# A streaming encoder on eight cores: half units moved, dt*A arrays on GpSimd, rows transposed in bf16

## The chip, the cores and the metric

The kernel runs on the 8 cores of one Trainium2 chip, each core on its own stream: no core waits for another. The metric is the device time of the slowest core in microseconds (us), the median over several executions. TensorE is PE in the rows, VectorE DVE, ScalarE ACT, GpSimd POOL; SP is a queue that only issues transfers. Each engine runs its own list of instructions strictly in order and waits for others by semaphores.

## The reference

Each core computes one layer of a hybrid encoder for 4096 new frames of 1024 channels, and 64 frames of a running stream:

```python
proj = einsum('bld,de->ble', x, w_in)          # z | x, B, C | dt | q | k, v
xbc  = silu(causal depthwise conv, width 4, of x, B, C)
dt   = softplus(dt_raw + dt_bias);  a = -exp(a_log)
y    = ssd_scan(xs, dt, a, B, C, state)        # h_t = exp(dt_t a) h_{t-1} + dt_t x_t B_t^T, y_t = h_t C_t
y    = gated_rms_norm(y + d_skip * xs, z, w)   # 8 heads x 64, 2 groups
o    = band attention with ALiBi and sinks     # 8 query heads, 2 KV heads, window 128
h    = layer_norm(alpha * x + [y ; o] @ w_out, ln1_g, ln1_b)
out  = layer_norm(alpha * h + (silu(h @ w_gate) * (h @ w_up)) @ w_down, ln2_g, ln2_b)
```

Outputs are `out` for both streams and the final states (convolution, SSD, K and V).

## The kernel before

**Tiles.** The 4096 frames are eight tiles of 512, each four blocks of 128 rows; tile 0 is the 64 sample frames, done along with tile 1. LAST is 8. Two sets of row buffers `hb` alternate from tile to tile; x, the mixer's sum, h and the output use the same rows in place.

**One order for all engines.** Lines 344 to 433 build a list ORDER of items (stage, tile, index). Each engine's program goes through that list and issues its own part of an item, after waits for semaphores. So the place of an item in ORDER is its place in the queue of every engine that has a part in it.

One round of ORDER, for tile t with the feed-forward part of tile t-1, is in three stretches:

- *Projections of t* (z, q, k, v, dt, x), with side items strewn between them by `interleave`: the end of the mixer of t-1 (`ob` 2, `oa` 3, `os` 3, `ob` 3), the second normalisation of t-2 (`la`: VectorE statistics and GpSimd 1/sqrt; `lb`: ScalarE normalises, GpSimd does the affine and stores y), and `ht`: TensorE transposes the normalised f32 rows of t-1, one column chunk of 128 for four blocks per item (L995), and ScalarE (even chunks, L1238) or VectorE (odd, L1518) evicts it with the scale g and the shift b of the first norm into `hT`. `ha`, behind them, is GpSimd's affine of the same rows in place (L633, L635), which only the later residual needs.
- *Gate and up products of t-1* (`gu`, 11 items, L1016) with the convolution of t (`cv`, `cs`) between them on VectorE and ScalarE.
- *Mixer of t* with the down projection of t-1 strewn in as filler for TensorE: `dn` items, each a half unit of 11 matmuls (L1048); 32 of them for a tile, 40 for tile 1. `before_stage` says how many halves stand ahead of each `dtb`, `ya`, `oa`, `pv` and `mt`.

**The mixer.** `mixer_slots` lays the blocks out as a pipeline over slots. For block b: `L` (VectorE L1411; in tiles 0 and 1 GpSimd L694) multiplies the triangle by dt*A, 128x1024; `sc` scores, `fa` transposes of x and B and the products of B and C, `seg` the segment sums from L, `pv` attention values, `MT` decay times B*C; one slot later `ya` the output of the scan, `bb` gate and squares (GpSimd: `rms`, `rrs`), `st` the state, `gn` the gated norm, `mt` transposes of both mixers' outputs into `mix`; two slots later `oa` the output product and `os` the statistics; three slots later `ob`, normalisation on ScalarE. The items of the last two slots are `left` and go to the next round. After the mixer come the transposes `xt` of the next tile's x.

**PSUM.** The eight banks are claimed in TensorE's order. `two` rotates over the pairs 2, 4, 6: each claim waits until the pair claimed three calls before is emptied. `dn` uses banks 0 and 1, `dense` banks 0 to 3, `ht` banks 4 to 7, `gu` all eight in turn.

## Time and profile before

| | |
|---|---|
| median of 3 runs | 1674.29 us (1669.86, 1674.29, 1687.13) |
| profiled execution | 1676.31 us |
| its span, slowest core | 1674.7 us |
| spans of all cores | 1656.5 to 1674.8 us, granted clock 0.964 to 0.979 |
| TensorE, VectorE, ScalarE, GpSimd busy | 1551.9, 1030.0, 618.9, 495.4 us |

The span is that of the slowest core, from its first instruction to its last; the profiled execution's own time is 1.6 us longer. Busy time is the union over an engine's instructions, and matmuls overlap one another, so an instruction's duration is more than its distance to the next. A wait is put down to the instruction whose end released it.

### The profile page before, as it was taken

What the parts mean: (1) busy time and instruction counts of PE and PEld (TensorE: products, weight loads), DVE (VectorE), ACT (ScalarE), POOL (GpSimd) and SP (SyncE); (2) the same over time, 40 slices, a digit from 0 to 9 for tenths busy, and PEclk for the clock granted to TensorE, in tenths of its full rate; (3) what the DMA queues carried; (4) which work ended last, traced back from release to release, by engine and by line L of the source; (5) the groups of instructions that cost most, each with busy time, mean ns of one, the idle gap of its engine ahead of it and who ended that gap; (6) DMA issues with size and microseconds to landing.
All of it is one profiled execution on the core that took longest, in us unless ns stands there. A gap on an engine that the chain in (4) does not pass through costs nothing.

```text
span 1674.7 us, 32331 instructions; the slowest of 8 cores (1656.5 to 1674.8 us)
## 1 busy us (share of the span) xinstructions
PE 1551.9 (93%) x11048; PEld 961.8 (57%) x11048; DVE 1030.0 (62%) x1598; ACT 618.9 (37%) x1104; POOL 495.4 (30%) x512
## 2 busy tenths in 40 slices
PE   6778999799999999999999999999998999997996
PEld 4544555576447754576447754576447754575455
DVE  3768374575657667586647667586647657485214
ACT  3535332344334443344334443344334443344110
POOL 1123042123900164013801174012800164013803
PEclk9867799899999999999999999999999999998999
DMA  9999379854664354633564354633664445522643
GB/s 200 220 199 128 77 162 212 162 136 125 206 199 106 113 164 152 170 108 115 189 199 109 109 161 154 170 109 103 200 198 94 116 140 166 168 72 81 201 127 112
DMA packets 70834, 248.25 MB, mean 148 GB/s; under 512 B 8912, under 2 KB 9936, under 8 KB 70198
## 3 DMA queue, kind: packets, MB, share of 16 engines
q1 hardware_dynamic: 56528, 196.86, 38.8%
q0 software_dynamic: 13856, 48.79, 16.5%
q8 instruction: 95, 1.56, 0.4%
q14 instruction: 61, 0.50, 0.1%
q10 hardware_dynamic: 294, 0.54, 0.1%
HBM read 245.17 MB, written 39.87 MB: 170 GB/s over the span
## 4 chain that ended last, share of the span: by engine, by line
PE 83%; DVE 7%; issue 4%; DMA 2%; ACT 2%; POOL 1%; DVEq 0%; SPq 0%; ACTq 0%; POOLq 0%
PE bank L1016 36%; PE bank L1048 16%; PE bank L821 7%; PE bank L986 7%; PE bank L808 3%; PE bank L995 2%; PE bank L914 1%; DVE sb_l L1292 1%; PE bank L837 1%; DMA sb_slot<-wp 1%; PE bank L936 1%; PE bank L788 1%; DVE sb_F L1368 1%; PE bank L850 1%; DMA sb_hb<-x 1%
## 5 line engine op out<-in xcount | busy, mean ns | idle before, releaser
L1016 PE MATMUL bank<-sb_hT,sb_slot 128*128 128x512 bf16 x2816 | 614.5, 381 | 3.0 <-DVE sb_hT L1518 2.1
L1016 PEld LDWEIGHTS bank<-sb_hT,sb_slot 128*128 128x128 bf16 x2816 | 275.4, 98 | 335.6 <-issue 15.4
L1048 PE MATMUL bank<-sb_slot,sb_act 128*128 128x256 bf16 x2816 | 334.0, 275 | 15.3 <-DMA sb_slot<-wp 7.6
L1048 PEld LDWEIGHTS bank<-sb_slot,sb_act 128*128 128x128 bf16 x2816 | 273.3, 99 | 54.2 <-issue 21.7
L1539 DVE TENSOR_TENSOR sb_act<-sb_sgf,bank 128x512 bf16<-128x512 f32 x176 | 118.2, 684 | 263.6 <-PE bank L1016 251.3
L1368 DVE SCALAR_TENSOR_TENSOR sb_F<-sb_pre,sb_cf,sb_F 128x512 f32<-128x512 bf16 x192 | 246.6, 1284 | 16.6 <-ACT sb_F L1149 2.7
L1251 ACT ACTIVATE sb_sgf<-bank 128x512 f32<-128x512 f32 x176 | 105.0, 597 | 409.7 <-PE bank L1016 368.1
L821 PE MATMUL bank<-sb_xT,sb_slot 128*128 128x512 bf16 x704 | 159.5, 384 | 0.0
L633 POOL TENSOR_TENSOR sb_hb<-sb_hb,sb_cf 128x1024 f32<-128x1024 f32 x61 | 152.2, 2495 | 20.4 <-ACT sb_hb L1262 19.8
L635 POOL TENSOR_TENSOR sb_hb<-sb_hb,sb_cf 128x1024 f32<-128x1024 f32 x61 | 151.6, 2485 | 9.1 <-POOL sb_hb L633 0.4
L986 PE MATMUL bank<-sb_wout,sb_mix 128*128 128x512 bf16 x528 | 123.1, 388 | 2.5 <-DVE sb_sgf L1453 2.4
L700 POOL TENSOR_SCALAR sb_rms<-sb_rss 128x2 f32<-128x2 f32 x33 | 6.3, 190 | 385.8 <-ACT sb_gn L1223 385.8
L625 POOL TENSOR_SCALAR sb_l<-sb_l 128x1 f32<-128x1 f32 x66 | 16.0, 242 | 346.5 <-DVE sb_l L1294 345.3
L821 PEld LDWEIGHTS bank<-sb_xT,sb_slot 128*128 128x128 bf16 x704 | 69.4, 99 | 80.7 <-issue 9.1
L1554 DVE SCALAR_TENSOR_TENSOR sb_hb<-sb_hb,bank 128x256 f32<-128x256 f32 x128 | 52.7, 415 | 65.0 <-PE bank L1048 64.8
L1509 DVE SCALAR_TENSOR_TENSOR sb_hb<-sb_hb,bank 128x1024 f32<-128x1024 f32 x32 | 39.1, 1221 | 79.3 <-PE bank L986 79.3
L986 PEld LDWEIGHTS bank<-sb_wout,sb_mix 128*128 128x128 bf16 x528 | 51.8, 99 | 61.9 <-issue 14.1
L1292 DVE BATCH_NORM_STATS2 sb_l<-sb_hb 128x6 f32<-128x512 f32 x128 | 81.8, 681 | 2.4 <-issue 1.5
L651 POOL DMA_DIRECT2D sb_hT<-x x28 | 15.2, 557 | 221.9 <-PE bank L1016 221.9
L1229 ACT COPY sb_mix<-bank 128x1024 bf16<-128x1024 bf16 x33 | 33.4, 1012 | 99.4 <-PE bank L977 99.2
L808 PE MATMUL bank<-sb_slot,sb_xT 128*128 128x256 bf16 x512 | 60.2, 280 | 2.6 <-ACT sb_mix L1229 1.3
L1234 ACT ACTIVATE sb_hb<-sb_hb,sb_l 128x1024 f32<-128x1024 f32 x32 | 39.7, 1240 | 50.6 <-POOL sb_l L629 50.6
(257 smaller groups left out, 1902.0 us busy)
## 6 DMA issues: line engine op xcount, KB each, us to landing
sb_slot<-wscr SPq DMA_DIRECT2D x287, 512.0 KB, 4.7
sb_hb<-x SPq DMA_DIRECT2D x32, 512.0 KB, 9.8
y<-sb_hb POOLq DMA_DIRECT2D x32, 512.0 KB, 4.3
sb_slot<-wp POOLq DMA_DIRECT2D x25, 512.0 KB, 10.6
wscr<-sb_slot SPq DMA_DIRECT2D x25, 512.0 KB, 10.3
sb_slot<-wscr SPq DMA_DIRECT2D x28, 384.0 KB, 6.6
sb_hT<-x POOLq DMA_DIRECT2D x28, 256.0 KB, 9.5
wscr<-wp POOLq DMA_DIRECT2D x14, 512.0 KB, 13.2
```

The costliest lines, as they stand in the source:

```text
L633: e.tensor_tensor(out=dst[:], in0=dst[:], in1=cfc(gcol, 1024), op=ALU.mult).then_inc(mine, 1)
L635: e.tensor_tensor(out=dst[:], in0=dst[:], in1=cfc(bcol, 1024), op=ALU.add).then_inc(mine, 1)
L808: m = e.matmul(pt[:, (bb - b) * 256:(bb - b + 1) * 256], x_of(t, kc, bb), sl[:, kc, :], start=kc == 0, stop=kc == 7)
L821: m = e.matmul(pt[:, 0:T], sl[:, kc, cols(cc)], xT[:, kc, :] if t else xT_s[:, kc, :], start=kc == 0, stop=kc == 7)
L986: m = e.matmul(bank(k + dh), mix[par][:, kc, :], wout[:, kc, dh * 512:(dh + 1) * 512], start=kc == 0, stop=kc == 7)
L1016: m = e.matmul(pt, sl[:, kc, cols(jj)], hT[:, kc, :], start=kc == 0, stop=kc == 7)
L1048: m = e.matmul(pt[:, 0:256], act_b[:, f, cols(b)], w_, start=f == 0, stop=f == 21)
L1251: e.activation(out=sg[jj], in_=bank(BK[("gu", t, j, 0)]), func=AF.Silu).then_inc(EV[("gu", t, j, 0)][0], 1)
L1292: e.bn_stats(out=s["st"][:, hh * 6:(hh + 1) * 6], in_=src[:, hh * 512:(hh + 1) * 512]).then_inc(mine, 1)
L1368: e.scalar_tensor_tensor(out=acc[a][:, 0:T], in0=pre_of(t)[:, i, k:k + T], scalar=cf[:, CW + i * 4 + k:CW + i * 4 + k + 1], in1=acc[a][:, ...
L1539: e.tensor_tensor(out=act_b[:, j, :], in0=sg[jj], in1=bank(BK[("gu", t, j, 1)]), op=ALU.mult).then_inc(EV[("gu", t, j, 1)][0], 1)
L1554: e.scalar_tensor_tensor(out=h, in0=h, scalar=ALPHA, in1=bank(BK[("dn", t, u)])[0:p1, 0:256], op0=ALU.mult, op1=ALU.add).then_inc(EV[("dn" ...
```

## The change

- `cast_rows(t)` is true for tiles 2 to 7. For these the first norm's affine on GpSimd (`ha`) comes first: for blocks 0 and 1 within the mixer, right after `ob`, for blocks 2 and 3 in the next projections. A new item `hc` has ScalarE copy the rows as bf16 into `hrow`, which is the memory of `UPP` (the convolution's output, free by then). `ht` has four items instead of eight, each with eight bf16 transposes, evicted by plain copies. All stand before the last projection; every side item of the projections has a fixed place (`with_proj`).
- `L` of blocks 1 to 3 of tiles 2 to 8 is made by GpSimd, that of block 0 stays on VectorE.
- Half units: the two ahead of `fa` of block 0 and the one ahead of `pv` of blocks 1 to 3 go; there is one after `fa` 0, one ahead of `seg` 0, two ahead of `pv` 0 and `ya` 0 each, one more ahead of `seg` 1; one of the last stands between the x transposes.
- The first half waits for gate unit 10 and only the second for the last one. Bank counters are set anew at `sc` of block 0 and at the first `gu`. The two memsets of the attention matrices go from `halo` to `cv` 4.

The diff, with the lines of context cut:

```diff
@@ -198,6 +198,12 @@
+        hrow = UPP[:].rearrange("p a b -> p (a b)").rearrange("p (b c) -> p b c", b=4)
+        def cast_rows(t):
+            return 1 < t < LAST
...
@@ -351,21 +357,36 @@
                     side.insert(min(len(side), 2 * n + 1), ("la", u, b))
-            if t > 1:
+            proj = first_projections() if t == 1 else projections(t) if t < NT else []
+            if cast_rows(t - 1):
+                u, late = t - 1, norm2(t - 2)
+                with_proj = {("z", t, 0): [("ob", u, 2), ("ha", u, 2)], ("z", t, 1): [("oa", u, 3)],
+                             ("q", t, 0): [("os", u, 3), ("la",) + late[0]],
+                             ("q", t, 1): [("ob", u, 3), ("ha", u, 3), ("la",) + late[1]],
+                             ("k", t, 0): [("la",) + late[2], ("hc", u, 0)],
+                             ("v", t, 0): [("la",) + p for p in late[3:]] + [("hc", u, 1)],
+                             ("x", t, 0): [("hc", u, 2), ("lb",) + late[0]], ("x", t, 1): [("lb",) + late[1]],
+                             ("x", t, 2): [("hc", u, 3)] + [("ht", u, c) for c in range(4)],
+                             ("x", t, 3): [("lb",) + p for p in late[2:]]}
+                side = []
+            elif t > 1:
                 side += hts[:4] + lbs[:1] + hts[4:6] + lbs[1:2] + hts[6:] + lbs[2:] if t < NT else hts + lbs
-                if t > 2:
+                if t > 2 and not cast_rows(t - 1):
                     side += [("ha", t - 1, b) for b in range(4)]
-            proj = first_projections() if t == 1 else projections(t) if t < NT else []
             else:
-                ORDER += interleave(proj[:-1], side, 1) + proj[-1:] if proj else side
+                if cast_rows(t - 1):
+                    for item in proj:
+                        ORDER += [item] + with_proj.get(item, [])
+                else:
+                    ORDER += interleave(proj[:-1], side, 1) + proj[-1:] if proj else side
...
@@ -381,7 +402,8 @@
             dn = [("dn", t - 1, u) for u in range(8 * nd(t - 1))] if t > 1 else []
-            before_stage = {"dtb": 3, "ya": 1, "oa": 1, "pv": 1, "mt": 3}
+            before_stage = {"dtb": 3, "ya": 1, "oa": 1, "mt": 3}
+            before_item = {("seg", t, 0): 1, ("pv", t, 0): 2, ("ya", t, 0): 2, ("seg", t, 1): 1}
...
@@ -389,6 +411,9 @@
                 main = [first, ("dta", t, 0), ("dtb", t, 0)] + main
+                if cast_rows(t):
+                    for b in range(2):
+                        main.insert(main.index(("ob", t, b)) + 1, ("ha", t, b))
...
@@ -411,17 +436,17 @@
                 for item in main:
-                    n = before_stage.get(item[0], 0)
+                    n = before_item.get(item, before_stage.get(item[0], 0))
                     queue = queue[n:]
-                    if item[0] == "L" and item[2] == 0:
+                    if item == ("fa", t, 0):
+                        ORDER += queue[:1]
+                        queue = queue[1:]
+                    if item == ("seg", t, 1) and queue:
                         queue = queue[2:]
-                    if item == ("seg", t, 1) and queue:
-                        ORDER += queue[:2]
-                        queue = queue[2:]
-                ORDER += interleave(queue[:-2], xts) + queue[-2:] if len(queue) > 2 else xts + queue
+                ORDER += xts[:2] + queue[:1] + xts[2:] + queue[1:]
...
@@ -685,12 +710,12 @@
                         e.dma_start(out=vp_d[:, :], in_=kvtok[:, 128:256]).then_inc(d_tok, 16)
-                elif st == "L" and t < 2:
+                elif st == "L" and (t < 2 or i):
                         e.wait_ge(pe_seg, gb)
-                    e.wait_ge(dve_dtA, no("dta", 1))
+                    e.wait_ge(dve_dtA, no("dta", max(t, 1)))
...
@@ -707,7 +732,10 @@
                 elif st == "ha":
-                    e.wait_ge(*((pe_ht, no("ht", t, 7)) if t else (pe_hts, 1)))
+                    if cast_rows(t):
+                        e.wait_ge(act_n1, no("ob", t, i))
+                    else:
+                        e.wait_ge(*((pe_ht, no("ht", t, 7)) if t else (pe_hts, 1)))
...
@@ -885,6 +913,8 @@
                             e.wait_ge(act_ab, 6)
+                    if t > 1 and i == 0:
+                        rot["pair"] = 2
...
@@ -928,7 +958,7 @@
                 elif st == "seg":
-                    e.wait_ge(*((dve_L, no("L", t, i) - 5) if t > 1 else (pool_L, gb + 1)))
+                    e.wait_ge(*((pool_L, gb + 1 - max(t - 1, 0)) if t < 2 or i else (dve_L, t - 1)))
...
@@ -987,12 +1017,20 @@
                 elif st == "ht":
-                    if i == 0:
-                        e.wait_ge(act_n1, no("ob", t, 3))
                     pt = bank(claim([4 + rot["ht"] % 4], ("ht", t, i)))
-                    for b in range(4):
-                        m = e.transpose(pt[:, cols(b)], hb[t % 2][b][:, cols(i)], ident_f)
+                    if cast_rows(t):
+                        if i == 0:
+                            e.wait_ge(act_hc, 4 * (t - 1))
+                        for c in range(2):
+                            for b in range(4):
+                                m = e.transpose(pt.bitcast(BF16)[:, cols(4 * c + b)], hrow[:, b, cols(2 * i + c)],
+                                                ident_b)
+                    else:
+                        if i == 0:
+                            e.wait_ge(act_n1, no("ob", t, 3))
+                        for b in range(4):
+                            m = e.transpose(pt[:, cols(b)], hb[t % 2][b][:, cols(i)], ident_f)
...
@@ -1002,7 +1040,8 @@
                     if i == 0:
-                        for c in (6, 7):
+                        rot["gu"] = 4
+                        for c in (2, 3) if cast_rows(t) else (6, 7):
...
@@ -1032,6 +1071,8 @@
                     if i == 0:
+                        e.wait_ge(*EV[("gu", t, 10, 1)])
+                    if i == 1:
...
@@ -1233,6 +1274,14 @@
                                  scale=s["rstd"]).then_inc(act_n1, 1)
+                elif st == "hc":
+                    e.wait_ge(pe_ya, g0(t) + 4)
+                    e.wait_ge(pool_h, HN[(t, i)])
+                    e.copy(out=hrow[:, i, :], in_=hb[t % 2][i][:]).then_inc(act_hc, 1)
+                elif st == "ht" and i % 2 == 0 and cast_rows(t):
+                    e.wait_ge(pe_ht, no("ht", t, i))
+                    e.copy(out=hT[:, 2 * i:2 * i + 2, :].rearrange("p c t -> p (c t)"),
+                           in_=bank(BK[("ht", t, i)]).bitcast(BF16)).then_inc(EV[("ht", t, i)][0], 1)
...
@@ -1361,6 +1410,11 @@
                     n, a = 3 * (no("cv", t, i) - 1), (no("cv", t, i) - 1) % 2
+                    if t > 1 and i == 4:
+                        e.wait_ge(pe_gu, 4 * no("gu", t - 1, 0) - 3)
+                        for ps, x in ((slice(0, 64), 1), (slice(64, 128), 2)):
+                            e.memset(xT[ps, 0:4, :].rearrange("p a b -> p (a b)").rearrange(
+                                "p (r x q) -> p r x q", x=4, q=64)[:, :, x, :], 0.0).then_inc(dve_zero, 1)
...
@@ -1369,11 +1423,6 @@
                 elif st == "halo":
-                    if t > 1:
-                        e.wait_ge(pe_gu, 4 * no("gu", t - 1, 0) - 3)
-                        for ps, x in ((slice(0, 64), 1), (slice(64, 128), 2)):
-                            e.memset(xT[ps, 0:4, :].rearrange("p a b -> p (a b)").rearrange(
-                                "p (r x q) -> p r x q", x=4, q=64)[:, :, x, :], 0.0).then_inc(dve_zero, 1)
...
@@ -1404,10 +1453,9 @@
                     e.nop().then_inc(dve_cum, 1)
-                elif st == "L" and t > 1:
-                    e.wait_ge(dve_dtA, no("dta", max(t, 1)))
-                    if gb:
-                        e.wait_ge(pe_seg, gb)
+                elif st == "L" and t > 1 and i == 0:
+                    e.wait_ge(dve_dtA, no("dta", t))
+                    e.wait_ge(pe_seg, gb)
...
@@ -1513,6 +1561,10 @@
                     l1n[0] += 3
+                elif st == "ht" and i % 2 == 1 and cast_rows(t):
+                    e.wait_ge(pe_ht, no("ht", t, i))
+                    e.tensor_copy(out=hT[:, 2 * i:2 * i + 2, :].rearrange("p c t -> p (c t)"),
+                                  in_=bank(BK[("ht", t, i)]).bitcast(BF16)).then_inc(EV[("ht", t, i)][0], 1)
                     e.tensor_scalar(out=hT[:, i, :], in0=bank(BK[("ht", t, i)]), scalar1=cf[:, G1C + i:G1C + i + 1],
```

## Rows read from the trace of the kernel before

**Rows 1.** The page: its head, and busy us, share and instructions of engines.
```profile
span 1674.7 us, 32331 instructions; the slowest of 8 cores (1656.5 to 1674.8 us)
...
PE 1551.9 (93%) x11048; PEld 961.8 (57%) x11048; DVE 1030.0 (62%) x1598; ACT 618.9 (37%) x1104; POOL 495.4 (30%) x512
```

**Rows 2.** Waits of PE: line, waited for: us in total, times, longest.
```profile
PE bank L995 <- ACT sb_hb L1234: 16.1, 8, 7.5
...
PE bank L943 <- DVE sb_pre L1442: 7.6, 7, 1.1
PE bank L936 <- DVE sb_sgf L1453: 7.3, 8, 1.0
...
PE bank L914 <- DVE sb_xT L1434: 5.7, 7, 0.9
...
PE bank L1048 <- DVE sb_act L1539: 5.1, 5, 1.5
PE bank L788 <- ACT sb_mix L1229: 4.7, 5, 1.0
...
PE bank L894 <- DVE sb_act L1539: 2.2, 2, 1.1
...
PE bank L1016 <- DVE sb_pre L1360: 0.9, 1, 0.9
...
PE bank L808 <- DVE sb_hb L1554: 0.7, 1, 0.7
```

**Rows 3.** Timeline of PE, tile 4: start us, us, operation, xcount [idle before].
```profile
691.42 3.76 PE L1048 MATMUL bank<-sb_slot,sb_act 128*128 128x256 bf16 x33 [0.89 <-DVE sb_act L1539]
695.02 0.31 PE L875 MATMUL bank<-sb_dtA,sb_cf 128*128 128x32 f32 x2
...
738.52 0.82 PE L936 MATMUL bank<-sb_L,sb_mst_r 128*128 128x512 f32 x2
...
758.85 0.61 PE L788 MATMUL bank<-sb_idb,sb_hT 128*128 128x128 bf16 x8 [0.31 <-issue]
759.29 2.57 PE L1048 MATMUL bank<-sb_slot,sb_act 128*128 128x256 bf16 x22
...
791.18 0.60 PE L995 MATMUL bank<-sb_cf,sb_hb 128*128 128x128 f32 x4
791.62 10.52 PE L821 MATMUL bank<-sb_xT,sb_slot 128*128 128x512 bf16 x48
```

**Rows 4.** Timeline of VectorE, tile 4 (the same columns).
```profile
694.33 0.19 DVE L1393 TENSOR_TENSOR sb_dtA<-sb_dtall,sb_Ab 128x32 f32<-128x32 f32 x1 [0.20 <-DVEq L1392]
...
720.53 0.68 DVE L1459 TENSOR_TENSOR sb_S<-sb_S,sb_edt 128x512 f32<-128x512 f32 x1
...
732.06 1.22 DVE L1411 TENSOR_TENSOR sb_L<-sb_cf,sb_dtA 128x1024 fp32r<-128x1024 f32 x1
...
739.05 1.22 DVE L1509 SCALAR_TENSOR_TENSOR sb_hb<-sb_hb,bank 128x1024 f32<-128x1024 f32 x1 [0.45 <-PE bank L986]
```

**Rows 5.** Timeline of VectorE in tile 1, and of GpSimd beside it.
```profile
131.94 2.09 DVE L1459 TENSOR_TENSOR sb_S<-sb_S,sb_edt 128x512 f32<-128x512 f32 x1
...
131.55 1.92 POOL L694 TENSOR_TENSOR sb_L<-sb_cf,sb_dtA 128x1024 fp32r<-128x1024 f32 x1
```

**Rows 6.** Timeline of both engines, 814 to 817.4 us.
```profile
814.24 2.63 POOL L635 TENSOR_TENSOR sb_hb<-sb_hb,sb_cf 128x1024 f32<-128x1024 f32 x1
...
814.76 2.66 DVE L1368 SCALAR_TENSOR_TENSOR sb_F<-sb_pre,sb_cf,sb_F 128x512 f32<-128x512 bf16 x1
...
816.82 2.82 POOL L633 TENSOR_TENSOR sb_hb<-sb_hb,sb_cf 128x1024 f32<-128x1024 f32 x1
```

**Rows 7.** Timeline of GpSimd, tile 4.
```profile
779.05 0.22 POOL L625 TENSOR_SCALAR sb_l<-sb_l 128x1 f32<-128x1 f32 x1 [2.32 <-DVE sb_l L1294]
...
787.46 2.36 POOL L633 TENSOR_TENSOR sb_hb<-sb_hb,sb_cf 128x1024 f32<-128x1024 f32 x1 [2.47 <-ACT sb_hb L1262]
```

**Rows 8.** Timeline of ScalarE, tile 4.
```profile
780.53 1.24 ACT L1234 ACTIVATE sb_hb<-sb_hb,sb_l 128x1024 f32<-128x1024 f32 x1 [1.77 <-POOL sb_l L629]
```

More of the change, by code:

```diff
@@ L257, in build @@
             "pe_dn", "pe_ini", "pe_gus", "pe_hts"))
-        act_ab, act_tap, act_silu, act_dt, act_edt, act_sb, act_sq, act_n1, act_n2, act_kvo = map(sem, (
-            "act_ab", "act_tap", "act_silu", "act_dt", "act_edt", "act_sb", "act_sq", "act_n1", "act_n2", "act_kvo"))
+        act_ab, act_tap, act_silu, act_dt, act_edt, act_sb, act_sq, act_n1, act_n2, act_kvo, act_hc = map(sem, (
+            "act_ab", "act_tap", "act_silu", "act_dt", "act_edt", "act_sb", "act_sq", "act_n1", "act_n2", "act_kvo", "act_hc"))
         dve_init, dve_kvh, dve_hal, dve_halo, dve_cv, dve_dt, dve_dtA, dve_cum, dve_L, dve_xdt, dve_xdte, dve_MT = map(
```

## The prediction, made before the result was known

> **What bounds the kernel now.** The page's busy table comes first: TensorE is busy 1551.9 of 1674.7 us, VectorE 1030.0, GpSimd 495.4 [rows 1]. So time can come off in three ways only: shorter TensorE work, closed TensorE gaps, or gaps at the two ends. The table of TensorE's waits then shows that the gaps of the middle tiles are few and the same in every tile [rows 2]: seven waits of about 1.08 us for the first transpose of the normalised rows (the eighth, 7.5 us, is behind tile 8 and is not touched), seven of 1.1 for `ya` of block 0 behind `MT` (L943 behind L1442), eight of 1.0 for `seg` of block 1 (L936), seven of 0.8 for `pv` of block 0 (L914), five of about 0.9 for the first down-projection half (L1048), five of 0.94 for a transpose of x behind `mix` (L788). All other stretches of TensorE in a middle tile are without a gap over 0.3 us. Their shares of time are small, but TensorE's queue is in order, so each is paid in full.
>
> The timeline of VectorE in the mixer is the second reading. In the steady blocks it idles only about 1 us of 14.3, so it is nearly as full as TensorE there. Anything that delays VectorE by over some tenths of a us comes out as a TensorE gap.
>
> **The change, part by part**, for one tile. A half unit (11 matmuls) takes 1.20 us: three run from 691.42 to 695.02 [rows 3].
>
> 1. *Half units to block 0.* The first half now waits for gate unit 10 only, the second for the last: one half covers the 0.89 us. The three halves then end about 1.06 us (the wait, and the issue with it) before 695.02, at 693.96, but dtA is written at 694.33 + 0.19 = 694.52 and seen by TensorE about 0.1 later [rows 4], so 0.6 us of a new wait stands there. From `fa` to `pv` of block 0 four halves stand where one stood, from `pv` to `ya` two where one stood (before `ya`), and one stands ahead of `seg` of block 1 where none stood. Each adds 1.20 or more against waits of 0.79, 1.08 and 0.96: all three go. The down-projection half between the x transposes covers 0.94 + 0.31. Removed: 0.89 + 0.79 + 1.08 + 0.96 + 0.94 + 0.31 = 4.97 us.
>
> 2. *What the halves leave bare.* `pv` of blocks 1 to 3 has no half ahead of it any more. For blocks 2 and 3 its PSUM pair is the one of `oa`, which VectorE must empty first: 1.22 us from about 0.5 us after `seg` starts [rows 3, 4]. `seg` and `st` take 0.66 and about 0.23. So `pv` can come 0.89 after `seg` starts and gets its banks at about 1.65 to 1.75: a new wait of 0.7 to 0.9 each. I take 0.7, since VectorE has lost an L and may be there sooner. For block 1 the pair is that of the scores, and the halves ahead of it cover that.
>
> 3. *L of blocks 1 to 3 on GpSimd.* VectorE loses 3 x 1.22 us [rows 4], GpSimd gains 3 x 1.92 [rows 5]. This is not free. In tile 1 the L of GpSimd ran from 131.55 to 133.47, and VectorE's product with two SBUF inputs, begun at 131.94, took 2.09 us instead of the 0.68 of tile 4 [rows 4, 5]: it ended 0.56 after the GpSimd instruction. The same is seen with the affine of the rows on GpSimd beside the convolution: the VectorE instruction of 814.76 lasted 2.66, to 0.55 past the end of L635 [rows 6]. VectorE instructions with one input in PSUM were not held up there. In the mixer `S`, `xdte`, `bb`, `gn` and `MT` have two SBUF inputs. On GpSimd's queue L of block 2 stands right behind the `rrs` of block 0, exactly when `gn` of block 0 is due: 1.8 us for VectorE, of which the three halves ahead of `mt` leave a TensorE wait of 0.95. L of block 3 stands behind the statistics of block 0's rows and catches `S` by about 0.4.
>
> The Trainium skill ("SBUF — State Buffer", section "Who interferes with whom") says the lock is held for the whole instruction and the other side fully blocks. For a GpSimd instruction that waits on VectorE the rows show less: 2.63 and 2.82 instead of 2.36, so 0.27 to 0.46 for an instruction of 0.68 [rows 6, 7]. By the page GpSimd's affines would end up to 0.3 us later for each meeting, some 0.5 us more a tile at `mt` of block 3, and the sum would be 3 us higher over six tiles.
>
> 4. *Affine rows inside the mixer (`ha` of blocks 0 and 1, tiles 2 to 7).* Each is two GpSimd instructions of 2.36 us [rows 7], one pair right after L of block 3, the other in the last slot. The first pair runs beside `ya` of block 2 and `fa` of block 3. Going through VectorE's queue in order with the durations of the rows, `xdte` loses about 0.8 and `bb` about 1.6; the eviction of `oa` stands behind `bb` in the queue, so `pv` of block 3 waits about 2.3 instead of the 0.7 above, and `seg` of block 3 waits 0.6 for its banks. The second pair holds up `bb` of block 3 (2.1) and, on GpSimd itself, the `rrs` of block 3 (1.0); behind the three halves that leaves 1.1 at `mt` of block 3. GpSimd instructions per mixer: 3 L and 4 affines, 15.2 us, of which I have VectorE or its supply held up for 7.7.
>
> New waits of a mixer: 0.6 + 0.95 + 0.7 + 0.6 + 2.3 + 1.1 = 6.25. Against 4.97 removed that is 1.3 us worse, six times: +7.7. In tile 8 (no `ha`, no x transposes) 3.72 go and 0.6 + 0.95 + 0.7 + 0.7 come: -0.8.
>
> 5. *Transposes in bf16.* Four f32 transposes take 0.44 us (791.18 to 791.62) and eight in bf16 the same (758.85 to 759.29) [rows 3]. So 32 cost 3.57 before (read over the tile's four groups) and 1.78 after: 1.79 saved. The 1.08 wait goes, as they now stand ahead of the last projection. What they need instead: the rows of block 3 are normalised at 781.77 (780.53 + 1.24) [rows 8] after the statistics of 779.05 [rows 7]; then GpSimd's affine, about 5 us, to 786.9; then ScalarE's cast, which no row shows. Its bounds are 0 and the 1.24 of ScalarE's f32 pass over 1024 columns [rows 8]; I take 1.2 as the same size. The last three x pieces take 10.4 us from 791.62, 3.45 each [rows 3]; TensorE, without 3.57 us of transposes and the 1.08, ends the third piece at 802.0 - 3.45 - 3.57 - 1.08 = 793.9. The cast stands behind the eviction of that piece's first half (about 793.0), so it ends at 794.2: a wait of 0.4. Evictions are 4 instead of 8, and the last projection's 3.5 us cover them. Saved: 1.79 + 1.08 - 0.4 = 2.5 us, for the projections of tiles 3 to 8: -14.8. Fewer affines are left beside the convolution, but no TensorE wait stands there, so this brings nothing.
>
> 6. *Bank counters set anew and memsets moved.* The waits L894, L1016 and L808 behind late evictions [rows 2] go: 2.2 + 0.9 + 0.7, -3.8. The two memsets leave the stretch before dtA, where VectorE idles anyway: 0. Loads on SP's queue wait for the same uses; the halves of one weight piece still lie further apart than the 4.7 us that section 6 of the page gives for a load: 0. Bounds of both: 0 to 1 us either way.
>
> Sum: 7.7 - 0.8 - 14.8 - 3.8 = -11.7 us. The profiled execution took 1676.3 us (span 1674.7 and 1.6 around it), so 1664.6; the median of the runs shown, 1674.3, is 2.0 lower, so 1662.5 is the forecast for the median.
>
> **The rivals.** *A: the meetings are absorbed.* VectorE has 3.66 us less work per tile, and a few tenths of shift let its instructions slip past GpSimd's. Then only 0.6 + 0.7 + 0.7 of waits are new: 4.25 less in six tiles and 0.95 in tile 8, 26.5 together, 1636. For it: VectorE's instructions on PSUM, about two thirds of its mixer work, are free. Against it: `rrs` and the next L stand side by side in one queue.
> *B: the rows come late.* The cast of block 3 also stands behind two other ScalarE passes over rows, whose statistics now wait behind the affine on GpSimd. If those come 2.5 to 3 us later than I read, the first transpose waits about as much and part 5 brings nothing: +16, 1678. For it: the chain from `oa` to the cast goes over four engines. Against it: 5 us of slack at the affine's end.
> *C: slower.* Every one of the seven GpSimd instructions of a mixer is met from its start by VectorE, and VectorE is the bound of slots 2 to 4. Then VectorE is held for 15.2 instead of 7.7 us: 7.5 more in six tiles, +45, 1707. It decides against the change from about 12.4 us held per tile (7.7 + 28/6), where 1691 is reached. For it: the convolution's rows, where nearly each VectorE instruction was held for a whole GpSimd one. Against it: GpSimd waits for `ob` and `os` between its instructions.
>
> **How the numbers follow.** A measurement of this kernel can tell about 1% from no change. Forecast 0.45 (its own range 1652 to 1674), A 0.30, B 0.17, C 0.08. The predicted time is the forecast's, 1662.5. The range goes from A's 1636 to 1682, past B and the upper bounds of parts 2 to 4; only C and the far end of A are left out. Faster by over 1% means under 1657.5: all of A and a third of the forecast, 0.46. Slower by over 1% is C and a trace of B, 0.10. The rest, 0.44, is within 1%.
>
> **What would show it.** In the profile after: L943, L936 and L788 gone from TensorE's waits, L914 there with waits of 0.7 and over 2 us for blocks 2 and 3, a wait of `mt` (L975) behind `gn`, a small one of L875 behind dtA; `S`, `gn` and `bb` on VectorE with longer means than before; transposes with 0.055 us each. If TensorE waits nowhere for `oa`'s eviction over 1 us, part 4 is wrong and A holds; if the transposes wait over 2 us, B.

## The result, and the profile after

The changed kernel is slower: the ratio to the kernel before is 1.0174, 95% interval 1.0145 to 1.0203. The forecast was 0.7% faster (1662.5 us, range 1636 to 1682), and the profiled execution took 1688.2 us. Whichever kernel runs, the cores of a die are sometimes granted a lower clock, and the ratios leave out executions in which this is strong. In a weaker form it is in the profile of before: its slowest core had a granted clock of 0.964, and its best cores (0.977 to 0.979) took 1656.5 to 1663.5 us. After, all cores are at 0.970 to 0.974 and take 1680.5 to 1687.1. So like is compared with like at about 1661 against 1683 us: +22 us, 1.3%.

The page of the changed kernel (core 1), with the busy times that answer to [rows 1]:

```profile
span 1686.6 us, 32339 instructions; the slowest of 8 cores (1680.5 to 1687.1 us)
...
PE 1539.1 (91%) x11048; PEld 946.3 (56%) x11048; DVE 972.8 (58%) x1565; ACT 635.6 (38%) x1116; POOL 520.6 (31%) x533
```

TensorE did the same 11048 matmuls, and on like cores is busy as long as before (1533.9 us on core 1 before, 1536.8 on core 5 after): the loss is mostly idle TensorE. (Two things of opposite sign hide in the busy time: the bf16 transposes are shorter, and at a lower clock the same matmuls last longer.) VectorE lost 57 us of busy time, GpSimd gained 25. TensorE's waits, to be held against [rows 2] (core 2, the slowest; waited for, us in total, times, longest):

```profile
PE bank L1005 <- DVE sb_gn L1533: 15.2, 15, 2.5
PE bank L944 <- DVE sb_hb L1557: 14.3, 15, 1.1
PE bank L966 <- DVE sb_xT L1482: 13.5, 6, 3.9
...
PE bank L1089 <- DVE sb_hb L1606: 8.1, 15, 0.9
PE bank L1027 <- ACT sb_up L1280: 5.9, 6, 1.7
...
PE bank L903 <- DVE sb_dtA L1442: 5.2, 7, 2.0
```

L943, L936, L788 and the wait of the half units for the last gate product [rows 2] are gone, as forecast. In their place stand `mt` behind `gn` (L1005), `pv` behind the eviction of `oa` (L944 behind L1557), `seg` behind `xsD` (L966), and three smaller ones: the half unit behind L1606, the bf16 transposes behind the cast (L1027), and the wait for dtA (L903), of which 3.7 us stood there before.

Where the time went is seen when each core's execution is cut at three points per tile: the first score matmul, the first z product, the first gate product. Medians over eight cores, tiles 3 to 7, from stretches at the full clock (TensorE timelines and the granted clock of each stretch):

```
us per tile          mixer   projections   gate and up   clock drops per core, us lost at most
before               71.8    40.3          76.0          0          0
changed              75.5    39.2          76.0          3 to 5     8.5 to 13.6
e1_ha_out            71.5    39.2          76.0          0 or 1     0 to 1.7
e2_L_dve             74.8    39.2          76.0          4 to 7     10.2 to 17.0
e3_both              71.1    39.2          76.0          0          0
e4_halves            75.5    39.2          76.0          3 to 5     5.1 to 8.5
e6_ha_L_halves       70.7    39.2          76.0          0          0
e8_nocast_Ldve       71.1    40.2          76.0          0          0
e10_mixed            69.5    39.2          76.0          0          0
e14_dtb4             70.0    39.2          76.0          4          6.8 to 8.5
e9_fill              78.5    39.2          76.0          5 or 6     8.5 to 11.9
e11_fill2            75.6    39.2          76.0          0 or 1     0 to 1.7
d1_read              75.7    39.2          76.0          2 to 5     5.1 to 10.2
d2_write             72.4    39.2          76.0          0          0
```

The mixer is 3.7 us longer per tile and the projections of most tiles 1.1 shorter. The medians of kernels with drops rest on the mixers that had none: 5 of 40 in e2_L_dve, 13 to 16 of 40 in the others. The last columns count the stretches in which the granted clock was 0.5 (1.2 GHz) instead of 1.0 (2.4 GHz), from 20 us into the mixer of tile 2 to 50 us into that of tile 8; each is 3.4 or 6.8 us long and costs at most half of that. Before there is none between these bounds in any of the eight cores. (Outside them, at the start of tile 2's mixer and in the last stretch, every kernel has some.)

Stage by stage the difference comes out. Six mixers at 3.7 are 22.2 us. The projections of tiles 3 to 8 give back 5.4: 0.5, 1.1, 1.1, 2.2 and 1.1, while those of tile 8 are 0.6 longer. The gate and up products of tiles 6 and 7 went from 77.3 to 76.0 us each, 2.6 together. With 8.5 for the clock, as on four of the cores, that is 22.7 us, against the 22 measured.

### The profile page after: what moved, and what is told of

It reads as the page before. It is cut to its first block, busy times and chain, and to the rows that moved or that the text cites. A ratio compares the mean times of both kernels' runs of the same rounds, so it can differ in the third digit from the quotient of the medians.

```text
span 1686.6 us, 32339 instructions; the slowest of 8 cores (1680.5 to 1687.1 us)
## 1 busy us (share of the span) xinstructions
PE 1539.1 (91%) x11048; PEld 946.3 (56%) x11048; DVE 972.8 (58%) x1565; ACT 635.6 (38%) x1116; POOL 520.6 (31%) x533
## 4 chain that ended last, share of the span: by engine, by line
PE 71%; DVE 13%; issue 7%; ACT 3%; DMA 2%; POOL 2%; DVEq 0%; SPq 0%; ACTq 0%; POOLq 0%
PE bank L1055 36%; PE bank L1089 11%; PE bank L1016 5%; PE bank L849 5%; PE bank L836 4%; DVE sb_l L1341 3%; PE bank L944 1%; DVE sb_hb L1557 1%; PE bank L816 1%; DVE sb_gn L1533 1%; DMA sb_slot<-wp 1%; DVE sb_F L1526 1%; DVE sb_uq L1379 1%; PE bank L1027 1%; DMA sb_hb<-x 1%
## 5 line engine op out<-in xcount | busy, mean ns | idle before, releaser
L1089 PE MATMUL bank<-sb_slot,sb_act 128*128 128x256 bf16 x2816 | 342.2, 278 | 15.1 <-DVE sb_hb L1606 8.2
L1422 DVE SCALAR_TENSOR_TENSOR sb_F<-sb_pre,sb_cf,sb_F 128x512 f32<-128x512 bf16 x192 | 197.1, 1026 | 16.3 <-ACT sb_F L1190 1.9
L658 POOL TENSOR_TENSOR sb_hb<-sb_hb,sb_cf 128x1024 f32<-128x1024 f32 x61 | 144.2, 2364 | 91.4 <-ACT sb_hb L1275 72.0
L660 POOL TENSOR_TENSOR sb_hb<-sb_hb,sb_cf 128x1024 f32<-128x1024 f32 x61 | 150.3, 2463 | 8.8
L1016 PE MATMUL bank<-sb_wout,sb_mix 128*128 128x512 bf16 x528 | 119.3, 379 | 2.9 <-DVE sb_sgf L1501 2.9
L719 POOL TENSOR_TENSOR sb_L<-sb_cf,sb_dtA 128x1024 fp32r<-128x1024 f32 x26 | 50.0, 1924 | 138.3 <-PE bank L966 116.1
L1606 DVE SCALAR_TENSOR_TENSOR sb_hb<-sb_hb,bank 128x256 f32<-128x256 f32 x128 | 51.5, 415 | 59.5 <-PE bank L1089 59.5
L1016 PEld LDWEIGHTS bank<-sb_wout,sb_mix 128*128 128x128 bf16 x528 | 51.4, 98 | 58.9 <-issue 3.6
L1557 DVE SCALAR_TENSOR_TENSOR sb_hb<-sb_hb,bank 128x1024 f32<-128x1024 f32 x32 | 38.9, 1215 | 74.0 <-PE bank L1016 74.0
L836 PE MATMUL bank<-sb_slot,sb_xT 128*128 128x256 bf16 x512 | 58.1, 274 | 3.0 <-ACT sb_mix L1270 1.3
```

The source lines that it names most:

```text
L658: e.tensor_tensor(out=dst[:], in0=dst[:], in1=cfc(gcol, 1024), op=ALU.mult).then_inc(mine, 1)
L660: e.tensor_tensor(out=dst[:], in0=dst[:], in1=cfc(bcol, 1024), op=ALU.add).then_inc(mine, 1)
L836: m = e.matmul(pt[:, (bb - b) * 256:(bb - b + 1) * 256], x_of(t, kc, bb), sl[:, kc, :], start=kc == 0, stop=kc == 7)
L1016: m = e.matmul(bank(k + dh), mix[par][:, kc, :], wout[:, kc, dh * 512:(dh + 1) * 512], start=kc == 0, stop=kc == 7)
L1089: m = e.matmul(pt[:, 0:256], act_b[:, f, cols(b)], w_, start=f == 0, stop=f == 21)
L1422: e.scalar_tensor_tensor(out=acc[a][:, 0:T], in0=pre_of(t)[:, i, k:k + T], scalar=cf[:, CW + i * 4 + k:CW + i * 4 + k + 1], in1=acc[a][:, ...
```

## How the mixer loses time

The slot of block 3 in tile 4 of the changed kernel, and the one behind it (core 2; start us, us, operation). GpSimd first, then VectorE, then TensorE:

```profile
731.76 1.90 POOL L719 TENSOR_TENSOR sb_L<-sb_cf,sb_dtA 128x1024 fp32r<-128x1024 f32 x1
733.61 2.36 POOL L658 TENSOR_TENSOR sb_hb<-sb_hb,sb_cf 128x1024 f32<-128x1024 f32 x1
736.12 2.62 POOL L660 TENSOR_TENSOR sb_hb<-sb_hb,sb_cf 128x1024 f32<-128x1024 f32 x1
...
750.76 2.40 POOL L658 TENSOR_TENSOR sb_hb<-sb_hb,sb_cf 128x1024 f32<-128x1024 f32 x1 [1.48 <-ACT sb_hb L1275]
753.31 2.64 POOL L660 TENSOR_TENSOR sb_hb<-sb_hb,sb_cf 128x1024 f32<-128x1024 f32 x1
...
756.38 0.70 POOL L728 TENSOR_TENSOR sb_rrs<-sb_rms,sb_cf 128x2 f32<-128x2 f32 x1
```

```profile
734.24 2.29 DVE L1507 TENSOR_TENSOR sb_S<-sb_S,sb_edt 128x512 f32<-128x512 f32 x1
...
737.63 1.65 DVE L1479 TENSOR_TENSOR sb_xT<-sb_xdt,sb_edt 128x512 bf16<-128x512 bf16 x1 [0.17 <-DVE sb_xdt L1473]
739.21 0.68 DVE L1482 TENSOR_TENSOR sb_xT<-bank,sb_cf 128x512 bf16<-128x512 bf16 x1
...
740.74 1.21 DVE L1557 SCALAR_TENSOR_TENSOR sb_hb<-sb_hb,bank 128x1024 f32<-128x1024 f32 x1
...
750.87 2.84 DVE L1526 TENSOR_TENSOR sb_F<-sb_sgf,sb_uz 128x512 f32<-128x512 f32 x1
```

```profile
740.13 0.70 PE L966 MATMUL bank<-sb_L,sb_mst_r 128*128 128x512 f32 x2 [1.87 <-DVE sb_xT L1482]
...
742.19 0.65 PE L944 MATMUL bank<-sb_Vt,sb_xT 128*128 128x65 bf16 x16 [1.12 <-DVE sb_hb L1557]
...
758.76 0.38 PE L1005 MATMUL bank<-sb_idb,sb_gn 128*128 128x128 bf16 x4 [1.52 <-DVE sb_gn L1533]
```

`S` (L1507) starts at 734.24, beside the first affine, and takes 2.29 us instead of 0.68; it ends 0.56 after that affine. `xdte` (L1479) meets the second: 1.65 instead of 0.69. So `xsD` (L1482) is ready at 739.89 only, and `seg`, which takes over its banks, waits 1.87 us. In the slot after it `bb` (L1526) meets the other pair of affines and takes 2.84, and `rrs` (L728) stands behind that pair in GpSimd's queue, hence 1.52 at `mt`. The prediction's part 4 has this mechanism, but not each meeting: it had `S` lose 0.4, `xdte` 0.8 and `bb` of this slot 1.6, and `S` lost 1.61, `xdte` 0.96 and `bb` nothing. It had `seg` at 0.6 and `pv` at 2.3, measured 1.87 and 1.12; that the sums are so near, 2.9 and 2.99, is in part luck.

What it did not have is in the stretches of 4 us on the same core (us; busy us of PE, PEld, DVE, ACT and POOL; behind them the granted clock). The first row is of before, core 5:

```profile
734.00:742.00 8.00, 8.00 (x69) 5.45 (x68) 6.94 (x13) 5.30 (x11) 1.05 (x3) 1.00 0.01 3
```

```profile
738.00:742.00 4.00, 1.20 (x6) 0.41 (x4) 4.00 (x6) 1.80 (x7) 0.93 (x2) 1.00 0.02 4
...
758.00:762.00 4.00, 3.11 (x32) 2.42 (x33) 3.26 (x8) 1.93 (x2) 1.07 (x3) 0.82 0.01 2
762.00:766.00 4.00, 4.00 (x36) 3.40 (x35) 0.93 (x2) 1.01 (x1) 0.00 (x0) 0.75 0.00 0
```

Before, TensorE was busy 8.00 of the 8 us from 734 to 742. Now it is busy 1.20 of 4.00 at 738, 3.11 at 758, and then its clock falls: 0.82 and 0.75 are the means of stretches that are partly at 0.5. In the mixers of core 5 the same is seen from tile to tile (tiles 4 and 5; above them tile 4 of before, core 1):

```profile
678.70:750.50 71.80, 66.66 (x657) 53.45 (x656) 55.60 (x101) 31.52 (x64) 9.77 (x21) 1.00 0.32 91
```

```profile
686.30:761.80 75.50, 67.61 (x657) 53.10 (x655) 56.87 (x96) 31.46 (x64) 24.49 (x28) 1.00 0.30 86
877.00:955.00 78.00, 70.44 (x657) 54.68 (x656) 58.28 (x96) 31.47 (x64) 24.43 (x28) 0.96 0.29 83
```

75.5 us at a clock of 1.00, 78.0 at 0.96, with the same instructions: 2.5 us for a drop of 6.8, less than half of it.

## The experiments

**e1_ha_out: the affines out of the mixer.**

```diff
-                if cast_rows(t):
-                    for b in range(2):
-                        main.insert(main.index(("ob", t, b)) + 1, ("ha", t, b))
-                with_proj = {("z", t, 0): [("ob", u, 2), ("ha", u, 2)], ...
+                with_proj = {("z", t, 0): [("ha", u, 0), ("ha", u, 1), ("ob", u, 2), ("ha", u, 2)], ...
```

> The changed kernel with one edit: the affines of the rows of blocks 0 and 1 (ha) leave the mixer and stand at the head of the next tile's projections. Theory M (port meetings): the affines hold up VectorE in slots 3 and 4; the waits of seg of block 3 (1.87 us), of mt of block 3 (1.5) and part of the pv of block 3 go, about 3.5 us in each of tiles 2 to 7, and with the long gap the drops of TensorE's clock in the mixer go too (3 to 5 per core, half of 3.4 or 6.8 us each, some 8 to 12 us together): 25 to 30 us less than the changed kernel, slightly under the kernel before, ratio 0.99 to 1.00. Rival H (bare halves): the waits come from the half units taken from pv; then the time hardly moves, ratio 1.01 to 1.02. Rival Q (queue order in the projections): GpSimd, with 20 us of affines there, makes the cast of block 3 late and the transposes wait over 2 us.

Ratio 0.994 (0.9919 to 0.9962), spans 1648.1 to 1653.2. The mixer is at 71.5, the clock at 0.977 to 0.980, and the projections do not get longer. That is not because nothing meets there. Most of VectorE's work beside the affines has one input in SBUF, or reads PSUM, and keeps its length, but short copies within SBUF are held up (core 5, start of the projections of tile 4):

```profile
561.39 2.35 POOL L655 TENSOR_TENSOR sb_hb<-sb_hb,sb_cf 128x1024 f32<-128x1024 f32 x1
```

```profile
561.41 2.37 DVE L1356 COPY sb_ks<-sb_ks 64x64 bf16<-64x64 bf16 x1
...
563.90 0.17 DVE L1356 COPY sb_ks<-sb_ks 64x64 bf16<-64x64 bf16 x1
...
570.69 1.22 DVE L1554 SCALAR_TENSOR_TENSOR sb_hb<-sb_hb,bank 128x1024 f32<-128x1024 f32 x1 [4.33 <-PE bank L1013]
```

The same copy takes 2.37 us beside an affine and, for the other group of heads, 0.17 at the seam of two, and VectorE then idles 4.33 us: no TensorE wait hangs on it. The kernel takes 32 us less than the changed one by the spans of like cores, from the place of four GpSimd instructions per tile. Theory M holds, H and Q fall.

**e2_L_dve and e3_both: L on VectorE.**

```diff
-                elif st == "L" and (t < 2 or i):      # GpSimd
+                elif st == "L" and t < 2:
-                elif st == "L" and t > 1 and i == 0:  # VectorE
+                elif st == "L" and t > 1:
```

> The changed kernel with one edit: L of blocks 1 to 3 is made by VectorE again. Theory M: the wait of mt of block 0 behind gn (0.6) goes, and the 1.6 that S loses in slot 3, but VectorE gets 1.22 us of work per block back ahead of the stages it delays, and the affines still meet it: 0 to 10 us less than the changed kernel, ratio 1.00 to 1.02. Rival L (L is the cause): the mixer falls back to its 72 us and the clock drops go, ratio 0.99 or less.

> The changed kernel with both edits: affines of blocks 0 and 1 in the projections, L on VectorE. What is left of the change is the half units, the bf16 transposes with fixed places, and the banks and memsets. Theory M: no GpSimd instruction over 1 us in the mixer, so no meetings; the mixer takes 71 to 73 us, the projections keep their 1.2 us gain: ratio 0.985 to 1.00. Rival H: with the halves taken from pv and VectorE fuller by L, the waits of pv for the eviction of oa grow to over 1.5 us for blocks 2 and 3 and the time stays above the kernel before, ratio over 1.00.

e2: ratio 1.0145 (1.0121 to 1.0169), mixer 74.8, 4 to 7 drops; its spans, 1679.7 to 1687.5, are those of the changed kernel, as the added drops take back what the mixer gained. e3: 0.9928 (0.9906 to 0.9949), mixer 71.1, no drop. With the affines in the mixer, L makes 0.7 us per tile; without them 0.4. Each time VectorE is better off with 1.22 us of its own work than with 1.9 us of GpSimd's to meet. L on GpSimd is not the cause of the loss, but it brings nothing either.

**e4_halves and e6_ha_L_halves: the half units as before**, with the rest of the changed kernel, and with the rest of e3_both.

```diff
-            before_stage = {"dtb": 3, "ya": 1, "oa": 1, "mt": 3}
-            before_item = {("seg", t, 0): 1, ("pv", t, 0): 2, ("ya", t, 0): 2, ("seg", t, 1): 1}
+            before_stage = {"dtb": 3, "ya": 1, "oa": 1, "pv": 1, "mt": 3}
+            before_item = {}
-                    if item == ("fa", t, 0):
-                        ORDER += queue[:1]
+                    if item[0] == "L" and item[2] == 0:
+                        ORDER += queue[:2]
```

> The changed kernel with the half units dealt out as before (two behind L of block 0, one ahead of each pv, none more ahead of seg, pv and ya of block 0); only the one between the x transposes stays. Theory M: the meetings stay, the halves only move waits: pv's 0.95 and 1.12 go, but 0.8 to 1.1 at pv, ya and seg of the first blocks come back; ratio 1.01 to 1.02, as the changed kernel. Rival H: the change's halves are the cause, and the ratio falls to 0.99 to 1.00.

> e3_both with the half units dealt out as before (only the one between the x transposes stays). It prices the moved halves by themselves, with no GpSimd work in the mixer. By the prediction's part 1 and 2 the moves take away 0.79 + 1.08 + 0.96 of waits per tile and leave 0.6 and two of 0.7, so this kernel is 2 us slower or up to 6 us faster than e3_both; the waits of pv (14 us) and of the half behind it (7.8) in e3_both speak for faster by 5 to 8.

e4: ratio 1.0097 (1.0078 to 1.0115). Its mixer is as long as the changed one at full clock (75.5), but the idle time lies elsewhere and each drop is shorter: 5.1 to 8.5 us lost instead of 8.5 to 13.6. e6: ratio 0.9966, with an interval from 0.9875 to 1.0058 that says nothing by itself; the stages at full clock do: mixer 70.7 against e3's 71.1 over 40 mixers. So the moved halves cost 0.4 us per tile against halves left alone. The reason is the bare `pv`. In e3_both (tile 3, TensorE):

```profile
526.84 0.65 PE L941 MATMUL bank<-sb_Vt,sb_xT 128*128 128x65 bf16 x16 [0.95 <-DVE sb_hb L1554]
...
532.83 1.36 PE L1086 MATMUL bank<-sb_slot,sb_act 128*128 128x256 bf16 x11 [0.86 <-DVE sb_hb L1603]
...
542.04 0.65 PE L941 MATMUL bank<-sb_Vt,sb_xT 128*128 128x65 bf16 x16 [0.95 <-DVE sb_hb L1554]
```

0.95 us at each `pv` of blocks 2 and 3, a little over the prediction's 0.7 to 0.9, and 0.86 at the half unit ahead of the next `ya`, whose PSUM bank VectorE empties late (L1603). That third wait was not in the sum; in e10_mixed, where the halves stand ahead of `pv` again, it is gone with the other two.

**e10_mixed and e14_dtb4: other places for the halves**, on e3_both.

```diff
-            before_item = {("seg", t, 0): 1, ("pv", t, 0): 2, ("ya", t, 0): 2, ("seg", t, 1): 1}
+            before_item = {("seg", t, 0): 1, ("pv", t, 0): 2, ("ya", t, 0): 2, ("seg", t, 1): 1,
+                           ("pv", t, 2): 1, ("pv", t, 3): 1}
-                    if item == ("fa", t, 0):
-                        ORDER += queue[:1]            # and one half instead of two behind seg of block 1
```

e14_dtb4 has `"dtb": 4` besides and none behind `seg` of block 1.

> e3_both (affines in the projections, L on VectorE) with other half units: one ahead of pv of blocks 2 and 3 again, taken from behind fa of block 0 and from the two behind seg of block 1. Part 2 of the prediction said that bare pv costs 0.7 to 0.9 us each. Theory: the waits of pv (14 us in all in e3_both) and those of the half behind them (7.8) go for the most part and nothing of like size comes: 8 to 15 us less than e3_both. Rival: VectorE is the bound there, and the waits move to mt and seg; within 3 us of e3_both.

> e10_mixed, the fastest so far, with one half unit moved from behind seg of block 1 to ahead of the dt step, where TensorE waits 0.8 us in each tile for dtA and 1.3 us ahead of ya of block 0. If the chain dtA, L, seg, decay, MT, ya is fixed in length, one more half within it fills 1.2 of the 2.1 us: 6 to 9 us less than e10_mixed in seven tiles. If the half only pushes the chain back (it stands ahead of the dt step by 0.4 us more than the wait), 0 to 4 us less.

e10: ratio 0.9862 (0.9848 to 0.9877), spans 1634.0 to 1640.7; it beats both kernels, and e3_both by 8 us (spans) to 10 us (medians). Its mixer takes 69.5 us. The waits of `pv` are gone and a wait of 1.29 at `st` of block 0 has come, the state's product, which now lies one half unit earlier against VectorE (TensorE, tile 3):

```profile
495.32 0.38 PE L897 MATMUL bank<-sb_dtA,sb_cf 128*128 128x32 f32 x2 [0.54 <-DVE sb_dtA L1436]
...
498.54 0.70 PE L960 MATMUL bank<-sb_L,sb_mst_r 128*128 128x512 f32 x2 [0.43 <-DVE sb_L L1453]
...
511.05 0.38 PE L984 MATMUL bank<-sb_xT,sb_Btok 128*128 128x256 bf16 x2 [1.29 <-DVE sb_xT L1476]
```

e14 was to fill the 0.54 at the `dt` step. Its ratio, 1.0034 (0.998 to 1.0088), holds long stretches of lower clock at both ends of the execution, so the stages decide: mixer 70.0 at full clock, against 69.5, and four clock drops per core, of which e10 has none. With no half between `seg` of block 1 and `st` of block 0 the wait for `xdte` grows from 1.29 to 2.54 (TensorE, core 3, tile 3):

```profile
509.53 0.38 PE L983 MATMUL bank<-sb_xT,sb_Btok 128*128 128x256 bf16 x2 [2.54 <-DVE sb_xT L1475]
```

The half was taken from the longer wait to fill the shorter. Both of its expectations are missed: it is slower.

**e8_nocast_Ldve: no bf16 transposes**, on e2's L and with the old place of the affines.

```diff
         def cast_rows(t):
-            return 1 < t < LAST
+            return False
```

> e3_both without its part 5: the rows are transposed in f32 behind the normalisation again, eight items with scale and shift in the eviction, affines after them, side items strewn in as before. This prices the bf16 transposes with their fixed places. By the prediction (2.5 us a tile for six tiles) it is 15 us over e3_both; by the traces of before and after, in which the projections went from 40.3 to 39.2 us, it is 6 to 8 us over.

Ratio 1.005 (0.9985 to 1.0116), too wide to decide; by stages the mixer is e3's 71.1 and the projections take 40.2 instead of 39.2. The bf16 part is worth 1.0 us in each of tiles 4 to 7 and 0.5 in tile 3, but it costs 0.8 in tile 8 (45.3 against 44.5): 3.7 us in all, less than both expectations.

**d1_read and d2_write: what GpSimd does to VectorE.** Both are e3_both with work of no use at the places of the affines in tiles 3 to 7:

```diff
+                elif st == "dy":
+                    e.wait_ge(act_n1, no("ob", t, i))
+                    for _ in range(3):        # d2: range(6), e.memset(spare[:], 0.0)
+                        ...
+                        e.tensor_tensor(out=spare[:], in0=spare[:], in1=cfc(L1G, 768), op=ALU.mult)
```

> e3_both with three products on GpSimd (768 columns, both inputs in SBUF, on a spare array that nobody reads then, about 5 us together) at each of the two places in the mixer from which the affines were taken, in tiles 3 to 7. They touch none of the data. Theory M (meetings at SBUF): S, xdte and bb of VectorE are held up as in the changed kernel, seg and mt of block 3 wait 1 to 2 us again, and clock drops come back: 15 to 25 us over e3_both. Rival D (it is the data: what waits is what needs the affine rows, or the order of ScalarE): as e3_both.

> As d1_read, but GpSimd only writes: six memsets of 768 columns at each place, with the same waits ahead of them, about 4 to 6 us. Theory M, narrow form (VectorE instructions with two SBUF inputs meet GpSimd's reads alone): S, xdte and bb keep their 0.68 us and seg of block 3 does not wait; only the rrs of block 3 behind the second group comes later (up to 1.5 us at mt of block 3): 0 to 8 us over e3_both. Rival Q (the place in GpSimd's queue is what costs): as d1_read.

d1: ratio 1.0076 (1.006 to 1.0093), mixer 75.7, 2 to 5 drops. d2: 0.9966 (0.9952 to 0.998), mixer 72.4, no drop. The groups of lines of d1, and then of d2 (out<-in, count, busy us, mean ns):

```profile
L1533 DVE TENSOR_TENSOR sb_F<-sb_sgf,sb_uz 128x512 f32<-128x512 f32 x32 | 35.0, 1094 | 0.0
...
L1514 DVE TENSOR_TENSOR sb_S<-sb_S,sb_edt 128x512 f32<-128x512 f32 x33 | 32.7, 990 | 0.0
...
L1486 DVE TENSOR_TENSOR sb_xT<-sb_xdt,sb_edt 128x512 bf16<-128x512 bf16 x28 | 21.5, 768 | 4.8 <-DVE sb_xdt L1480 4.8
...
L749 POOL TENSOR_TENSOR sb_spare<-sb_spare,sb_cf 128x768 f32<-128x768 f32 x30 | 59.3, 1975 | 19.4 <-ACT sb_hb L1282 16.6
```

```profile
L1514 DVE TENSOR_TENSOR sb_S<-sb_S,sb_edt 128x512 f32<-128x512 f32 x33 | 26.4, 802 | 0.0
...
L1533 DVE TENSOR_TENSOR sb_F<-sb_sgf,sb_uz 128x512 f32<-128x512 f32 x32 | 21.9, 683 | 0.0
L1486 DVE TENSOR_TENSOR sb_xT<-sb_xdt,sb_edt 128x512 bf16<-128x512 bf16 x28 | 19.4, 692 | 4.8 <-DVE sb_xdt L1480 4.8
...
L749 POOL MEMSET sb_spare<- 128x768 f32 x60 | 44.3, 738 | 21.1 <-ACT sb_hb L1282 15.1
```

`bb` goes from 683 to 1094 ns in the mean when GpSimd reads, `S` from 802 to 990, `xdte` from 692 to 768; beside the memsets they are not held up at all, though GpSimd is busy for 4.4 us at each place. What remains in d2 is the queue: `rrs` of block 3 stands behind the memsets, and `mt` waits for it, which makes the 1.3 us of mixer over e3_both. In d1 the products are 5.9 us at each place, somewhat more than the affines' 5.0 (2.36 + 2.62), so it overstates them a little: 4.6 us of mixer over e3_both (75.7 for 71.1), where the affines themselves make 3.7 (74.8 in e2 for 71.1). No data of the kernel depends on either, so rival D falls, and rival Q is right for a quarter of the loss: (72.4 - 71.1) of (75.7 - 71.1).

The Trainium skill ("SBUF — State Buffer", section "Who interferes with whom") says this split in one sentence: a VectorE instruction with two SBUF inputs "contends with a GpSimd instruction that reads SBUF", not with one that only writes. The two means of `bb`, 1094 and 683 ns, agree.

**e9_fill and e11_fill2: filling the idle time**, on the changed kernel.

```diff
+                    if i == 3 and cast_rows(t):       # at seg: into the next half unit's bank
+                        e.wait_ge(*released[kk])
+                        spend(bank(kk), 8)            # matmuls of 512 columns, later overwritten
+                    if i == 3 and cast_rows(t):       # at mt; in e11 into mt's own pair, 7 of them
+                        spend(bank(k + 1), 7)
```

> The changed kernel with idle time of TensorE filled: ahead of seg and of mt of block 3 in tiles 2 to 7, where TensorE waits 1.9 and 1.5 us, it does 8 and 6 more matmuls of 512 columns (1.7 and 1.3 us) whose result is overwritten by the next half unit. This tells the clock's part from the waits' part. Theory K (the clock drops follow the thin stretches and cost 8 to 14 us per core): the waits turn into work of the same length, the drops in the mixer go, and the kernel is 8 to 12 us shorter though it does 17 us more of matmuls. Rival W (the drops are independent of the gaps, or the waits carry all of the loss): drops stay, and the time is the same as the changed kernel or up to 10 us longer.

> e9_fill mended: there the added matmuls ahead of mt of block 3 waited for the eviction of a half unit, which stands behind gn in VectorE's queue, 17.7 us in all, and so they came after the wait instead of in it. Now the 7 of them write into the half of mt's own pair that mt does not use, which is free at once; the 8 ahead of seg of block 3 stay. Theory K (the clock drops follow the thin stretches): drops in the mixer mostly go, and the kernel is 5 to 12 us under the changed kernel although it does 19 us more of matmuls. Rival W (the added work takes the place of waits one for one and the clock does not change): as the changed kernel, within 4 us, with its 3 to 5 drops per core.

e9 (ratio 1.0245, 1.0225 to 1.0265) did not do what it should: its 6 matmuls at `mt` went into the next half unit's bank and waited for an eviction behind `gn`. TensorE's waits of e9:

```profile
PE bank L797 <- DVE sb_hb L1616: 17.7, 6, 3.2
```

Its drops were 5 or 6 per core, for 3 to 5 in the changed kernel. e11 mends that. Its ratio, 1.0239 (1.0163 to 1.0316), holds such stretches too and decides nothing. By stages it is plain: all 40 mixers of tiles 3 to 7 ran at the full clock, at a median of 75.6 us, with 15 matmuls more in each. The changed kernel had 15 such mixers, at 75.5, and the other 25 had a drop and took 76.9 to 79.1. From the first score product of tile 3 to that of tile 8 e11 takes 960.0 to 960.2 us on all cores and the changed kernel 964.4 to 969.6: 4 to 9 us less with more work, near the 5 to 12 of theory K. So the drops follow from the idle time: take it away with work of no use and the clock stays, at no cost in time.

## Why the prediction was wrong, by its steps

Three steps failed. The mixer's sum was put at +1.3 us per tile and measured +3.7; the transposes were to save 14.8 us and the projections gave 5.4; and the clock of TensorE had no term in the sum at all and cost 8.5 to 13.6 us on a core.

*Part 1, halves to block 0*: right. L943, L936, L788 and the waits of the first half and of `pv` 0 went, the wait for dtA came (0.54 for 0.6).

*Part 2, bare pv*: the mechanism was right and the size near (0.95 and 1.12 for 0.7 and 2.3, the second measured behind `seg`'s own wait), but the later wait for the half unit's bank, 0.86, was missed.

*Part 3, L on GpSimd*: right in kind. `gn` of block 0 was held up and `mt` waited 0.57 for 0.95. As a whole L costs 0.4 to 0.7 us per tile.

*Part 4, affines in the mixer*: the step that is the cause. e1 and d1 show it. It was costed, with some of the meetings at other instructions than they had, and the waits in slots 3 and 4 came to 1.87 + 1.12 + 1.52 = 4.5 us for 4.0 forecast. The rest of the shortfall of the mixer's sum is in what lies around it. The new waits of tile 4 (0.54, 0.16, 0.57, 0.95, 0.86, 1.87, 1.12, 1.52) are 7.6 us against 6.25. Less the 4.97 removed that would be +2.6 per mixer; +3.7 was measured, so 1.1 us more lie in pieces that no wait row shows. Most of it counts as busy time: the same 657 matmuls are busy for 67.61 us instead of 66.66. Busy time is a union of overlapping instructions, so a gap that breaks an overlap would add to it; that this is the reason is not shown. Forecast was +1.3. Over six tiles: 14 us.

*Part 5, bf16 transposes*: 1.1 us in most tiles (e8: 1.0) for 2.5, and in tile 8 a loss of 0.6. Eight transposes in 0.44 us and the vanished 1.08 were right. The chain to the cast was 0.4 us later than I read, and two more waits came, for VectorE's evictions of k and v (tile 5, core 2):

```profile
789.34 1.89 PE L849 MATMUL bank<-sb_xT,sb_slot 128*128 128x512 bf16 x8 [0.18 <-DVE sb_ks L561]
791.69 7.07 PE L849 MATMUL bank<-sb_xT,sb_slot 128*128 128x512 bf16 x32 [0.47 <-DVE sb_Vt L1386]
799.59 1.95 PE L1027 MATMUL bank<-sb_idb,sb_up 128*128 128x128 bf16 x32 [0.83 <-ACT sb_up L1280]
```

0.18 + 0.47 + 0.83 = 1.48 where 0.4 stood. The later cast is rival B in small; the two evictions stood in no rival. Over six tiles 5.4 us for 14.8: 9 us.

*Part 6, banks and memsets*: near. The waits of L894 and L1016 went, and the gate and up products of tiles 6 and 7 are 1.3 us shorter each. The 0.7 us of L808 stayed, for the eviction of a half unit as before (L836 behind L1606).

*The step that is missing*: the clock. The prediction has no term for TensorE's clock, which was 1.00 through all middle tiles of the profile of before, and left open what the new waits would do to it. It cost at most 8.5 us on four cores, 11.9 on one and 13.6 on three, the slowest among them.

14 + 9 + 8.5 to 13.6 is 32 to 37 us, which leads from -11.7 to between +20 and +25; +22 was measured. Rival C, the slower case with a chance of 0.08, named the mechanism but not its size: VectorE was not held for the 12.4 us per tile that it asked for. Its busy time in tile 4's mixer went from 55.60 to 56.87 us, though 3.66 of L and 0.97 of two memsets had left it, so it was held for about 5.9. The time still rose by over 1%, with the clock and the projections doing the rest. The chance was too small above all because one price was missing on that side.

## What to carry to other kernels

Work is moved to GpSimd at the price of what it does to VectorE, not only of its own time: where VectorE is nearly full and feeds TensorE's banks, a GpSimd instruction that reads SBUF holds VectorE's instructions with two SBUF inputs, and its copies within SBUF, until it ends. Here 10.0 us of affines per tile cost 4.0 us of mixer (75.5 against 71.5) and clock drops besides, and the same instructions in a stage where no TensorE wait hangs on VectorE cost nothing (e1 against the changed kernel: 32 us for one place in the order). The trace of before held the price already, in other stages, where the two engines met. And when a change thins TensorE's work in a stretch, look at the granted clock there: here 22 us of added mixer time brought 8.5 to 13.6 more at the lower level. Filler belongs ahead of the longest wait, found anew after each move (e10 against e14).
